# A dense stage with three places for U's parts, seven for V rows, and three PSUM banks for each of its two products

### Which function is being tuned?

```python
def peer_ffn(x, w_q, sub_keys, u_tab, v_tab):          # in blocks of 128 tokens
    q = (xb @ w_q).reshape(T, PEER_HEADS, 2, PEER_QDIM // 2)
    s = jnp.einsum('thpc,hpkc->thpk', q, sub_keys)
    ...                                                # top 16 of 16 x 16 candidates: ids and best_s
    g = jax.nn.softmax(best_s, axis=-1)
    ue = u_tab[ids]                                    # tables of 16384 x 1024
    ve = v_tab[ids]
    act = jax.nn.gelu(jnp.einsum('td,thkd->thk', xb, ue), approximate=False)
    w = (g * act).astype(xb.dtype)
    return jnp.einsum('thk,thkd->td', w, ve)
```

### Which lines change?

U's high and low parts get three places each (`USLOTS`), the low parts' third one at the place of the eighth row of `vring`, which has seven left (`VS`). The first product uses three PSUM banks in turn in place of two, the second one three in place of four (`HP_BANKS`, `OP_BANKS`). The splitting of U block n+2, on ScalarE and on VectorE, stands at the beginning of step n in place of its end. The loads on SyncE are as before.

```diff
+HP_BANKS, OP_BANKS = 3, 3
-VS = 8
+VS = 7
+USLOTS = 3
...
-            (16384, 20480, 24576, 28672, 32768, 74208, 78304, 131552))]
+            (16384, 20480, 24576, 28672, 32768, 74208, 78304))]
...
-        uh = at(HN + 24576, "uh", [P, 2, DK, P], F32R)
-        ul = at(MID + 82400, "ul", [P, 2, DK, P], F32R)
+        uh = [at(offset, f"uh{k}", [P, DK, P], F32R) for k, offset in enumerate((HN + 24576, HN + 28672, MID + 4096))]
+        ul = [at(MID + offset, f"ul{k}", [P, DK, P], F32R) for k, offset in enumerate((82400, 86496, 131552))]
...
+        def out_part(g, k):
+            return HP_BANKS + (g * 8 + k) % OP_BANKS
...                                                   # ScalarE
-            def split_u(g, c):
-                act.wait_ge(u_in[c % 2], 16 * (g * (GC // 2) + c // 2 + 1))
-                nc.scalar.copy(uh[:, c % 2, :, :].rearrange("p k e -> p (k e)"), u_raw[:, c % 2, :]).then_inc(uh_ready, 1)
+            def split_u(n):
+                act.wait_ge(u_in[n % 2], 16 * (n // 2 + 1))
+                if n >= USLOTS:
+                    act.wait_ge(hp_ready, n - USLOTS + 1)
+                nc.scalar.copy(uh[n % USLOTS][:, :, :].rearrange("p k e -> p (k e)"), u_raw[:, n % 2, :]).then_inc(uh_ready, 1)
...
             def group(g, first=False, last=False):
-                if first:
-                    act.wait_ge(h1_ready, NB * PT)
-                else:
-                    act.wait_ge(op_ready, g * 8)
                 for c in range(GC):
                     n = g * GC + c
+                    if n + 2 < NKEY:
+                        split_u(n + 2)
+                    if c == 0 and first:
+                        act.wait_ge(h1_ready, NB * PT)
+                    elif c == 0:
+                        act.wait_ge(op_ready, g * 8)
                     act.wait_ge(v_in[c], 16 * (g + 1))
                     nc.scalar.copy(vh[:, c, :], v_raw[:, c % VR, :]).then_inc(vh_ready, 1)
                     act.wait_ge(hp_ready, n + 1)
...
-                    nc.scalar.activation(hg[:, c % 2, :], ps[:, c % 2, :], ACT.Gelu).then_inc(gelu_ready, 1)
+                    nc.scalar.activation(hg[:, c % 2, :], ps[:, n % HP_BANKS, :], ACT.Gelu).then_inc(gelu_ready, 1)
...
-                    if c < 2:
-                        split_u(g, c + 2)
-                    elif not last:
-                        split_u(g + 1, c - 2)
...                                                   # VectorE
                 for c in range(GC):
                     m = g * GC + c
+                    if m + 2 < NKEY:
+                        low_u(m + 2)
                     dve.wait_ge(vh_ready, m + 1)
                     nc.vector.tensor_tensor(vl[:, c, :], v_raw[:, c % VR, :], vh[:, c, :].bitcast(F32),
                                             ALU.subtract).then_inc(vl_ready, 1)
...
-                    if c < 2:
-                        low_u(g, c + 2)
-                    elif not last:
-                        low_u(g + 1, c - 2)
...
-                    nc.vector.tensor_tensor(dst, dst, ps[:, 2 + k % 4, :], ALU.add).then_inc(op_free, 1)
+                    nc.vector.tensor_tensor(dst, dst, ps[:, out_part(g, k), :], ALU.add).then_inc(op_free, 1)
...                                                   # TensorE
-                    if not first or c >= 2:
-                        pe.wait_ge(gelu_ready, n - 1)
+                    if n >= HP_BANKS:
+                        pe.wait_ge(gelu_ready, n - HP_BANKS + 1)
...
-                    if not first or k >= 4:
-                        pe.wait_ge(op_free, g * 8 + k - 3)
+                    if not first or k >= OP_BANKS:
+                        pe.wait_ge(op_free, g * 8 + k - OP_BANKS + 1)
```

More of the change, by code:

```diff
@@ L829, in _ @@
                         act.wait_ge(x_used, (NB - 1) * (QB - 1) + c + 1)
-                        split_u(0, c)
+                        split_u(c)
                 if Q % QB == QB - 1:
@@ L1208, in weights, with low_u @@
                 nc.vector.tensor_tensor(flat(hsel)[:, cs], flat(hsel)[:, cs], flat(gA)[:, cs], ALU.mult).then_inc(wA_ready, 1)
-            def low_u(g, c):
-                n = g * GC + c
+            def low_u(n):
                 dve.wait_ge(uh_ready, n + 1)
-                nc.vector.tensor_tensor(ul[:, c % 2, :, :].rearrange("p k e -> p (k e)"), u_raw[:, c % 2, :],
-                                        uh[:, c % 2, :, :].rearrange("p k e -> p (k e)").bitcast(F32),
+                high = uh[n % USLOTS][:, :, :].rearrange("p k e -> p (k e)").bitcast(F32)
+                nc.vector.tensor_tensor(ul[n % USLOTS][:, :, :].rearrange("p k e -> p (k e)"), u_raw[:, n % 2, :], high,
                                         ALU.subtract).then_inc(ul_ready, 1)
@@ L1285, in _ @@
                 dve.wait_ge(x_used, (NB - 1) * (QB - 1) + c + 1)
-                low_u(0, c)
+                low_u(c)
             dve.wait_ge(h1_ready, NB * PT)
@@ L1614, in group @@
                     pe.wait_ge(uh_ready, n + 1)
-                    if not first or c >= 2:
-                        pe.wait_ge(gelu_ready, n - 1)
+                    if n >= HP_BANKS:
+                        pe.wait_ge(gelu_ready, n - HP_BANKS + 1)
                     for k in range(DK):
                         for w, xx in ((uh, xh[1]), (uh, xl[1]), (ul, xh[1])):
-                            last = mm(ps[:, c % 2, :], w[:, c % 2, k, :], xx[:, k, :],
+                            last = mm(ps[:, n % HP_BANKS, :], w[n % USLOTS][:, k, :], xx[:, k, :],
                                       start=k == 0 and w is uh and xx is xh[1], stop=k == DK - 1 and w is ul)
@@ L1626, in second @@
                         for w, v in ((wh, vh), (wh, vl), (wl, vh)):
-                            last = mm(ps[:, 2 + k % 4, :], w[:, c, tt * P:(tt + 1) * P], v[:, c, dh * 512:(dh + 1) * 512],
+                            last = mm(ps[:, out_part(g, k), :], w[:, c, tt * P:(tt + 1) * P], v[:, c, dh * 512:(dh + 1) * 512],
                                       start=c == 0 and w is wh and v is vh, stop=c == GC - 1 and w is wl)
```

### What did one profiled run look like?

The page is one execution under the profiler, slowest core; times in us unless marked ns, Lnnn a source line. Parts: engine busy times, 40 slices in busy tenths (PEclk is TensorE's granted clock), DMA queues, the critical chain, the costliest instruction groups (busy, mean ns, idle before and its releaser), DMA issues.

```text
span 3059.2 us, 33748 instructions
## 1 busy us (share of the span) xinstructions
PE 2829.4 (92%) x12016; PEld 2160.4 (71%) x12016; DVE 2351.0 (77%) x3821; ACT 975.0 (32%) x1335; POOL 1603.0 (52%) x1235
## 2 busy tenths in 40 slices
PE   7999699999799999998899999999999999899998
PEld 3546544788588887887677777777777777677776
DVE  2787952578998888896587878778787878787886
ACT  2014232211256656663222222223131322222233
POOL 1999300111023666663466667666666666666640
PEclk9999589999899999999999999999999999999999
DMA  3111010212447999999887878788887878787883
GB/s 118 42 42 56 1 41 1 83 42 83 183 155 247 325 327 344 335 350 357 325 296 262 295 270 296 270 292 290 274 289 272 287 273 291 253 293 265 297 294 145
DMA packets 253976, 685.16 MB, mean 224 GB/s; under 512 B 31984, under 2 KB 97648, under 8 KB 248432
## 3 DMA queue, kind: packets, MB, share of 16 engines
q0 software_dynamic: 104448, 335.81, 31.6%
q1 hardware_dynamic: 83568, 313.65, 28.1%
q10 hardware_dynamic: 65792, 33.56, 3.8%
HBM read 611.60 MB, written 71.30 MB: 223 GB/s over the span
## 4 chain that ended last, share of the span: by engine, by line
PE 48%; DVE 28%; DMA 9%; issue 6%; another core or an unknown queue 5%; DVEq 3%; ACT 1%; POOL 1%; SPq 0%; ACTq 0%; POOLq 0%
PE ps L1627 16%; DVE ps L1240 9%; PE ps L1619 9%; PE ps L1550 6%; DMA vring<-in_u_tab,idsA 6%; PE ps L1592 5%; DVE hnT L921 3%; PE ps L1478 3%; PE ps L1387 2%; DMA u_raw<-in_uT 2%; DVE ul L1213 2%; DVE lx L1087 1%; PE ps L1347 1%; DVE wl L1307 1%
## 5 line engine op out<-in xcount | busy, mean ns | idle before, releaser
L554 POOL DMA_INDIRECT vring<-in_v_tab,idsA x512 | 560.0, 1094 | 431.0 <-DVE ps L1240 270.0
L1240 DVE SCALAR_TENSOR_TENSOR ps<-vring,hsel,ps 128x1024 f32<-128x1024 f32 x508 | 652.5, 1284 | 16.1 <-DMA vring<-in_v_tab,idsA 0.9
L529 POOL DMA_INDIRECT hsel<-hidden,idsE x384 | 432.8, 1127 | 125.7 <-issue 110.4
L1619 PE MATMUL ps<-xh,uh 128*128 128x512 f32 x1024 | 419.2, 409 | 63.4 <-DVE ul L1213 49.7
L1627 PE MATMUL ps<-vh,wh 128*128 128x512 f32 x1024 | 403.6, 394 | 26.9 <-DVE wl L1307 25.1
L1619 PE MATMUL ps<-xh,ul 128*128 128x512 f32 x1024 | 415.4, 406 | 11.3 <-issue 11.0
L1619 PE MATMUL ps<-xl,uh 128*128 128x512 f32 x1024 | 412.4, 403 | 10.3 <-issue 10.1
L1627 PE MATMUL ps<-vh,wl 128*128 128x512 f32 x1024 | 406.0, 396 | 0.0
L1627 PE MATMUL ps<-vl,wh 128*128 128x512 f32 x1024 | 404.0, 395 | 0.0
L1318 DVE TENSOR_TENSOR acc<-acc,ps 128x512 f32<-128x512 f32 x256 | 175.1, 684 | 256.0 <-remote 148.9
L859 ACT CAST vh<-v_raw 128x1024 fp32r<-128x1024 f32 x128 | 133.8, 1045 | 733.5 <-remote 631.5
(11 more groups left out here) (188 smaller groups left out, 5007.8 us busy)
## 6 DMA issues: line engine op xcount, KB each, us to landing
xraw<-in_uX SPq DMA_DIRECT2D x128, 512.0 KB
u_raw<-in_uT SPq DMA_DIRECT2D x128, 512.0 KB
v_raw<-in_v_tab SPq DMA_DIRECT2D x128, 512.0 KB
gates<-gbuf ACTq DMA_DIRECT2D x16, 2048.0 KB
gt<-gates SPq DMA_DIRECT2D x32, 1024.0 KB
hidden<-hst SPq DMA_DIRECT2D x93, 256.0 KB
wqbuf<-in_w_q SPq DMA_DIRECT2D x16, 512.0 KB, 3.4
vring<-in_v_tab,idsA POOLq DMA_INDIRECT x512
```

The lines of the kernel that those rows point to most:

```text
L529: nc.gpsimd.indirect_dma_start(out=hsel[:, n, k:k + 1], out_offset=None, in_=hidden_items, in_offset=bass.IndirectOffsetOnAxis(ap=idsE[:, ...
L554: nc.gpsimd.indirect_dma_start(out=vring[q % VS][:, :], out_offset=None, in_=v_rows, in_offset=bass.IndirectOffsetOnAxis(ap=idsA[:, n, k:k ...
L1240: nc.vector.scalar_tensor_tensor(out=bank2(6), in0=vring[slot][:, :], scalar=w, in1=bank2(6), op0=ALU.mult, op1=ALU.add).then_inc(cb_done, 1)
L1619: last = mm(ps[:, c % 2, :], w[:, c % 2, k, :], xx[:, k, :], start=k == 0 and w is uh and xx is xh[1], stop=k == DK - 1 and w is ul)
```

### How fast was the old version?

| | |
|---|---|
| median of 3 runs (lowest, highest) | 3057.89 us (3057.15, 3069.89) |
| the profiled execution: its own time, its span | 3061.0 us, 3059.2 us |
| busy: TensorE, VectorE, GpSimd, ScalarE | 92%, 77%, 52%, 32% of the span |
| mean granted TensorE clock | 0.961 |
| moved from and to HBM | 611.60 MB read, 71.30 MB written, 223 GB/s |
| chain of work that ended last, by engine | PE 48%, DVE 28%, DMA 9%, issue 6% |

### What was expected?

TensorE paces the dense stage; the change closes a loop through U's transfer. Three steps add 11.6 us, less about 1 us of waits: 10.5 us in about 30 groups, 310 us, so 3365 us, between 3200 and 3510.

### Did it help?

Slower: a run takes 9.5% more time than it did.

The changed kernel takes 3354.74 us (median of 10 runs, 3339.31 to 3359.43) against 3058.38 us for the kernel before (10 runs): 1.0953 of its time by the means of these runs, with a 95% interval of 1.0932 to 1.0974. By the medians that is 296 us more. The profiled execution has a span of 3351.6 us and a mean granted TensorE clock of 0.928.

A forecast was written before the change was run, and what follows sets the result against it.

The forecast's parts named there:

- The loop and its size: Dense stage, low part of V to next: one U transfer per step, 9.7 us a step, 3.9 us more.
- the prediction's sum: Three steps of each group are in the loop: 11.6 us more a group, before TensorE's removed waits are taken off.
- the 5.7 us: Estimated landing of a U block in the loop, down from 7.48 us as slower steps let row gathers rest.
- The wait for U that the change was to remove: TensorE's first product waited 49.7 us for U's low parts; removing such waits gives back about 1 us a group.
- The way to the other side: If U lands within 3 us, the loop does not bind, TensorE's waits go: about 2990 us; faster 0.07.
- The fourth bank: Second product's fourth PSUM bank: hardly used, since VectorE keeps up with the partial sums; no size given.

### Why was the prediction right?

**The main cause.** The change makes the kernel 296 us slower because it wants each block of U one step's work earlier, while SyncE still issues that block behind a V block that has to wait for VectorE. That closes a loop with one transfer in each step: low part of V, issue, landing, high and low part of U, next low part of V. With U's loads issued ahead of V's and nothing else altered, the changed kernel took 3074.12 us in place of 3354.74, against 3060.37 for the kernel before. With the split moved back to the end of the step, and the loads in their old order, it took 3069.97.

**The loop and its size.** The prediction read a landing of 7.48 us in the trace before, estimated 5.7 us for a slower stage, and from that a step of 9.7 us in place of 5.8. Measured were a median landing of 5.3 us and a mean step of 9.03 us in place of 6.00. Three steps of a group give 9.1 us more, where the prediction's sum had 11.6; the rest of a group, for which it took 1 us off, became 0.5 us longer. The two errors partly cancel: a group's period grew by 9.6 us for the 10.5 forecast, in 31 groups 298 us, where 310 were forecast and 296 measured. So the mechanism was right, and the closeness of the total is in part luck, all the more as the 5.7 us had no sum behind them: they lie between the 3.4 us of another load and the 7.48 of the row. It was right that the landing is not a constant. The reason given, that the gathers of V rows go by VectorE's steps, so that slower steps leave U more of the transfers' rate, fits the traces but was not tested by itself: GpSimd's wait for VectorE at these gathers grew from 270.0 to 664.7 us, and in the stage's middle the DMA share fell from 0.80 to 0.69; the two rows are of before and of after, with PE, PEld, DVE, ACT and POOL busy time and counts, then granted clock, DMA share and GB/s.

```profile
1550.00:2900.00 1350.00, 1258.32 (x5209) 989.84 (x5208) 1072.94 (x1132) 342.84 (x455) 897.74 (x816) 0.98 0.80 280
```

```profile
1550.00:2900.00 1350.00, 1105.62 (x4338) 864.45 (x4337) 903.54 (x945) 287.58 (x381) 681.89 (x684) 0.91 0.69 233
```

**That a wait stands on the issuing engine.** SyncE's own waits (us in total, times, longest us) for the low part of V at the V load are these, before and after.

```profile
SPq L459 <- DVE vl L1297: 1335.9, 120, 32.2
```

```profile
SPq L464 <- DVE vl L1303: 1433.4, 114, 33.8
```

After the change there is none for U's parts: U's load was free to go and stood behind the other one. The Trainium skill says the same in "DMA: Bandwidth & Descriptors", section "Anatomy of one DMA — SWDGE (gpsimd) path": a wait for a semaphore happens on the sequencer that issues, not in the DMA engines. This trace agrees. The wait itself is not new; new is that U is wanted within a landing of its end. That section's fit for a transfer started from GpSimd, 2.0 us and the bytes at 436 GB/s, would by estimate make 3.2 us of 512 KB; here, issued from SyncE and ahead of V, U landed in 3.24 us in one turn of the loop, and in 4.1 us in the median over the stage.

**The wait for U that the change was to remove.** The prediction took about 1 us a group off for it. TensorE's wait for U's low parts fell from 49.7 to 39.6 us, 0.3 us a group: mis-sized, but small. The wait for U had moved, by way of VectorE, to the last part of W.

**The way to the other side.** The prediction held that with a landing within 3 us the loop would not bind, and that the time would then be about 2990 us. Both steps were wrong. By its own terms a turn with 3 us is 0.5 + 3 + 1.06 + 1.24 + 1.2 = 7.0 us, still more than the 5.8 of a step before; and with U issued just ahead of V behind the same wait, a landing of 4.1 us in the median, the mean step was 7.90 us and the kernel took 3257.85 us. With the loop open (U's loads ahead of V's and of their wait) TensorE's waits for U's low parts were gone altogether, and the kernel still took 3074.12 us, no faster than before. Two waits took the gain: 66.2 us for the last part of W in place of 25.1, and 36.4 us for a bank of the second product, which before there never was. The first goes with the split at the beginning of the step, which puts one more low part of U ahead of a group's last part of W (an estimated 35 us in 31 groups); no run tested that by itself.

**The fourth bank.** The prediction said that it was hardly used, as VectorE keeps up with the partial sums. In the changed kernel as it stands this nearly holds: 8.3 us of waits for a bank. With the split back at the end of the step and three banks there is no such wait at all. With the split at the beginning and U's loads ahead there are 36.4 us of it; with two banks for the first product and four for the second they were gone, and the time was 3061.73 us, 12 us less by the medians, which is hardly clear of the noise.

### What carries over to other kernels?

Before an operation is moved earlier in a loop, find for each operand when its load can be issued, and not only when its place is free: on one issuing engine a load is as late as the wait of the load ahead of it. If the earlier use comes within a landing of the operation that releases that wait, the pipeline closes into a loop, and its period is the landing and all the operations between; it shows in the chain of waits as the same few lines over and over. Turn the loads round first, which is one edit: here that alone made the kernel before 0.6% faster, and took the changed one from 1.095 to 1.004.

### What did the runs show of the hardware that was not expected?

After a stop, TensorE's matmuls come at about half the rate for a while. Its timeline after the change, behind a wait for W:

```profile
2262.85 0.79 PE L1629 MATMUL ps<-vh,wh 128*128 128x512 f32 x1 [5.88 <-DVE wl L1313]
2263.44 0.63 PE L1629 MATMUL ps<-vl,wh 128*128 128x512 f32 x1
2263.86 0.63 PE L1629 MATMUL ps<-vh,wl 128*128 128x512 f32 x1
2264.29 0.63 PE L1629 MATMUL ps<-vh,wh 128*128 128x512 f32 x1
```

They start 0.43 us apart, where 0.23 is the rule in this stage: the granted clock from 2262.85 to 2267.70 us was 0.50, the lower of the clock's two levels, 1.2 GHz, after 5.88 us of idling. The granted clock in the middle of the stage fell from 0.98 to 0.91 with the change. Its price is small beside the wait itself: from the end of the last part of W to the next group's first product it is 19.3 us after against 18.3 before (means over the stage), and in this 1 us there is also whatever the banks cost.

VectorE stands still once in most groups in the second product, up to 9.3 us, with its releaser unnamed ("remote"), before and after the change alike (148.9 and 144.9 us in all). One such stop after the change:

```profile
2291.76 0.69 DVE L1320 TENSOR_TENSOR acc<-acc,ps 128x512 f32<-128x512 f32 x1 [7.99 <-remote]
```

By the kernel's code VectorE waits there for one thing alone, TensorE's signal that a part is done. In this stop TensorE's matmuls ran on until 2288.8, and at 2291.7 three such signals came within 0.3 us: by these records the signals were late, not the matmuls. With four banks TensorE hardly ever waited for VectorE there (not at all before, 4.0 us with U's loads ahead); with three it did where the split stood at the beginning of the step (8.3, 17.2 and 36.4 us), and not where it stood at the end. Why the signals come late was not tried, and stays open.
